# Second tile projected and normalised among the last value pages; experts of the first head chosen before the sample rows' normalisation

## The diff under test

1. TensorE runs both halves of tile 1's `w_out` product ahead of the last four value pages, one page in each half, where before half of the second product came after them. VectorE does norm2 of tile 1 directly behind that of tile 0, and the sample rows' attention values are fitted into its waits.
2. Of `w_query`, the first 256 columns are fetched as a transfer of their own (1 MB), waiting for all but two pages. Queries and scores of unit 0 are computed from them ahead of the sample rows' projection. `sub_keys` is fetched earlier.
3. VectorE does topk of unit 0 ahead of norm2 of the sample rows. The copy of the permuted indices for `expert_v` (`rows_picked(0)`) moves into the dot products of unit 0.
4. TensorE computes all eight queries of tile 0 first (each over 128 columns), then the same eight for tile 1 and the sample rows.
5. The gather order: in unit 0 the `expert_v` gathers begin at the 14th `expert_u` gather, and four of them follow in unit 1's loop; the halves of the `expert_v` ring change places.

Left out of the diff below are moved functions that stay the same, the page counter of `values` (now counted in pages), and waits whose counts follow from the new order.

```diff
 
 def v_col(s):
 
-    return (UR + (s + UR // 2) % UR) * DM
+    return (UR + s) * DM
 
 
 class Tally:
...
         GV = MOD[:, 2 * DM:5 * DM]
         KQN = W2[0:NB, :]
         EV = SN[0:NB, 2048:2560]
-        YP = LT[:, 512:1024], W2[:, 0:N]
+        YP = [R1[:, 4096 + N * e:4096 + N * (e + 1)] for e in range(2)]
         NS = SN[0:NB, 0:512]
 
         BI, BA, BO, BQ = 4, 11, 19, 21
-        SLOT = [0, 1, 2, 3] + [n % 2 for n in range(4, BQ)] + [3, 2]
+        SLOT = [0, 1, 2, 3] + [n % 2 for n in range(4, BQ)] + [2, 3]
         WQ_LATE = MOD[:, 0:4 * DM]
         SGATE, SSCALE, SSHIFT = RA[0:NB, 5 * DM:6 * DM], MOD[0:NB, 5 * DM:6 * DM], MOD[0:NB, 4 * DM:5 * DM]
         ADA = [(0, n) for n in range(4)] + [(1 + n // 4, BA + n) for n in range(8)]
...
                     ada(n, 1 + (n - BA) // 4, (n - BA) % 4)
                 if c in (8, 9):
                     weights(BO + c - 8, w_o, c - 8)
+                if c == 10:
+                    q.wait_ge(sems("kv_used"), KQ + 16)
+                    load(SKN.rearrange("p (s d) -> p s d", s=2), A["sub_keys"].rearrange("o s n d -> (o n) s d"), "sk_in")
                 if c == 9:
                     q.wait_ge(sems("ada_out"), 12)
                     q.dma_start(mods[:, 2 * DM:], MOD[0:NB + 1, 2 * DM:]).then_inc(sems("mods_out"), 16)
...
                     load(SSCALE, mods[0:NB, 4 * DM:5 * DM], "ln1_in")
             w_q = A["w_query"].rearrange("o (k p) n -> (o p) k n", p=P)
 
+            first = ring[:, SLOT[BQ], :].rearrange("p (k n) -> p k n", k=KT)
+            q.wait_ge(sems("kv_used"), 2 * KQ - 2)
+            load(first[:, :, 0:2 * P], w_q[:, :, 0:2 * P], "wq_first")
+            load(first[:, :, 2 * P:N], w_q[:, :, 2 * P:N], block_sem(BQ)[0])
             q.wait_ge(sems("kv_used"), 2 * KQ)
-            load(SKN.rearrange("p (s d) -> p s d", s=2), A["sub_keys"].rearrange("o s n d -> (o n) s d"), "sk_in")
-            for j in range(2):
-                weights(BQ + j, w_q, j)
+            weights(BQ + 1, w_q, 1)
             q.wait_ge(sems("h2_ready"), 2)
             load(SSHIFT, mods[0:NB, 3 * DM:4 * DM], "ln1_in")
             q.wait_ge(sems("cs_stored"), 32)
...
             q.wait_ge(sems("idx_ready"), 1)
             for k in range(UR):
                 gather_u(0, k)
+                if k in (2, 5):
+                    rsqrt(2)
             for k in range(UR, PK):
                 gather_u(0, k)
-                if k > UR:
-                    gather_v(0, k - UR - 1)
-            gather_v(0, UR - 1)
+                if k >= PK - 3:
+                    gather_v(0, k - PK + 3)
+            gather_v(0, 3)
             for n in range(LAST - 1):
                 q.wait_ge(sems("idx_ready"), n + 2)
                 for k in range(PK):
                     gather_u(n + 1, k)
-                    if n or k >= UR:
+                    if n == 0 and k < UR // 2:
+                        gather_v(0, UR // 2 + k)
+                    elif n or k >= UR:
                         gather_v(n, k)
             q.wait_ge(sems("idx_ready"), LAST + 1)
             for k in range(PK):
...
                     m = tr(bank[b0 + step * (k // 4)][:, (k % 4) * rows:(k % 4 + 1) * rows], H2[0:rows, t, k * P:(k + 1) * P])
                 E.op(m, "tail_mm")
 
-            def values_between(k):
-
-                if k == 5:
-                    values()
-
-            values()
+            def page_at(at):
+
+                def between(k):
+                    if k == at:
+                        values(1)
+                return between
+
             E.wait("kq_used", 2)
-            y_rows(1, 0, values_between)
-            y_rows(1, 1, None, range(0, 4))
-            values()
+            y_rows(1, 0, page_at(5))
+            E.op(y_rows(1, 1, page_at(0)), "y_mm")
+            values(4)
             h2_T(0)
             E.wait("smem_ready")
             for h in range(MH):
                 m = tr(bank[5][0:NB, h * P:(h + 1) * P], numS[:, h * 8:(h + 1) * 8])
             E.op(m, "smem_mm")
+            q.wait_ge(sems("sk_in"), 16)
+            for e in range(2):
+                m = tr(bank[7][:, e * P:(e + 1) * P], SKN[:, e * P:(e + 1) * P])
+            E.op(m, "tail_mm")
 
             E.wait("vo_ready")
             for e in range(2):
                 m = mm(bank[6][0:NB, :], cst[:, C_SUM + 8 * e:C_SUM + 8 * e + 8], VO[:, e, :],
                        start=(e == 0), stop=(e == 1))
             E.op(m, "gate_mm")
-            E.op(y_rows(1, 1, None, range(4, KT)), "y_mm")
-            q.wait_ge(sems("sk_in"), 16)
-            for e in range(2):
-                m = tr(bank[4][:, e * P:(e + 1) * P], SKN[:, e * P:(e + 1) * P])
-            E.op(m, "tail_mm")
-
+
...
+            E.wait("h2T_out")
+            q.wait_ge(sems("wq_first"), 16)
+            for c in range(2):
+                queries(c, bank[FIRST_BANK[c]], slice(0, P))
+            E.wait("h2T_out")
             E.wait("smem_ready")
-            E.wait("h2T_out", 2)
             mix_T(2, 4)
+            q.wait_ge(sems("q_out"), 2)
+            scores(0)
             E.wait("mixT_out")
             for j in range(2):
                 E.op(sample_parts(bank[6 + j], ring[:, SLOT[BO + j], :]), "tail_mm")
...
                 E.wait("mixT_out")
                 E.op(mm(bank[6 + j][0:NB, :], cst[:, C_SEL:C_SEL + NB], YP[j]), "y_mm")
 
...
             block_in(BQ)
-            for c in range(4):
-                if c >= 2:
+            E.wait("h2T_out")
+            for c in range(2, 8):
+                if c == 4:
+                    pick_rows(0)
+                    block_in(BQ + 1)
+                if c >= 4:
                     q.wait_ge(sems("q_out"), c - 1)
-                queries(c, bank[4 + c % 2], slice(0, P))
-                if c == 1:
-                    q.wait_ge(sems("q_out"), 2)
-                    scores(0)
-            q.wait_ge(sems("q_out"), 4)
-            h2_T(1)
-            scores(1)
-            E.wait("h2T_out")
+                queries(c, bank[FIRST_BANK[c]], slice(0, P))
+                if c == 4:
+                    q.wait_ge(sems("q_out"), 4)
+                    scores(1)
+            q.wait_ge(sems("q_out"), 8)
             h2_T(2)
             E.wait("h2T_out")
             for c in range(8):
-                if c == 4:
-                    block_in(BQ + 1)
                 if c >= 4:
-                    q.wait_ge(sems("q_out"), c + 1)
-                queries(c, bank[Q_BANK[c]], slice(P if c < 4 else 0, R))
+                    q.wait_ge(sems("q_out"), c + 5)
+                queries(c, bank[Q_BANK[c]], slice(P, R))
                 if c % 4 == 3:
                     used()
                     q.sem_inc(sems("v_slot_free"), UR // 2)
-                if c == 3:
-                    pick_rows(0)
 
             def late_queries(c):
 
                 if c % 4 == 0:
                     q.wait_ge(sems("wq_in"), 16 * (c // 4 - 1))
-                q.wait_ge(sems("q_out"), c + 3)
+                q.wait_ge(sems("q_out"), c + 7)
                 queries(c, bank[Q_BANK[c]], slice(0, R))
                 if c == 11:
                     E.sync()
...
                 E.wait("tail_mm")
                 h, e = c // 2, c % 2
                 new = bank[Q_BANK[c]]
-                if c < 4:
+                if c < 8:
                     E.op(a.activation(QT[:, h + PH + 1, e, :], new[:, P:2 * P], ACT.Copy))
                 else:
                     E.op(a.activation(QT[:, h:h + PH + 2:PH + 1, e, :], new[:, 0:SEQ].rearrange("p (t r) -> p t r", t=2), ACT.Copy))
                 for j in range(2):
                     E.op(a.activation(QT[:, PH, e, 64 * j + h * NB:64 * j + (h + 1) * NB], new[:, SEQ:R], ACT.Copy), "q_out" if j else None)
 
-            for c in range(4):
-                E.wait("tail_mm")
-                E.op(a.activation(QT[:, c // 2, c % 2, :], bank[4 + c % 2][:, 0:P], ACT.Copy), "q_out")
             h2T_out(1)
+            for c in range(2, 6):
+                first_query_out(c)
             h2_to_bank(0)
+            for c in range(6, 8):
+                first_query_out(c)
+            h2T_out(2)
             best(0)
-            h2T_out(2)
             for c in range(8):
                 query_out(c)
...
                     E.op(v.tensor_tensor(y[:, e * N:(e + 1) * N], bank[2 * e + t if t < 2 else 6 + e][sl, :], g1[:, e * N:(e + 1) * N], ALU.mult))
                 E.sync()
                 step(v.scalar_tensor_tensor(y, x, ALPHA, y, ALU.mult, ALU.add))
-                for src, dst, scale, shift, name in ((y, x, RA[sl, 2 * DM:3 * DM], RA[sl, 3 * DM:4 * DM], None),
-                                                     (x, h2, vec(1, SSCALE), vec(2, SSHIFT), "h2_ready")):
+                for turn, (src, dst, scale, shift, name) in enumerate(((y, x, RA[sl, 2 * DM:3 * DM], RA[sl, 3 * DM:4 * DM], None),
+                                                     (x, h2, vec(1, SSCALE), vec(2, SSHIFT), "h2_ready"))):
                     var = mv[sl, 2 * t + 1:2 * t + 2]
```

(123 more changed lines are left out.)

## What the kernel has to compute

```python
# adaLN: six vectors of 1024 per row from c
h = standardize(x) * (1 + sc1) + sh1
attn, mem = mixer(h @ w_in)          # sample rows read 128 pages of cache_k and 128 of cache_v
mixed = concat([attn * beta_attn, mem * beta_mlstm])
x = layer_norm(ALPHA * x + g1 * (mixed @ w_out), ln1_g, ln1_b)
h2 = standardize(x) * (1 + sc2) + sh2
# PEER: 8 heads, per row and head the best 16 of 128*128 experts
qry = h2 @ w_query                    # 1024 x 2048
half = qry . sub_keys                 # two halves of 128 keys
idx = top16(half1 + half2); g = softmax(best)
act = gelu(h2 . expert_u[idx])        # gathered rows of 1024 values
f = sum(g * act * expert_v[idx])
y = layer_norm(ALPHA * x + g2 * f, ln2_g, ln2_b)
```

## Baseline

| | before |
|---|---|
| median of three runs | 1117.0 us |
| profiled execution's own time | 1115.76 us |
| its span in the trace | 1113.8 us |
| busy: TensorE, VectorE, GpSimd, ScalarE | 857.8, 750.7, 629.0, 101.3 us |
| norm2 of tile 0 ends on VectorE (timeline) | 356.1 us |
| first dot product of the experts starts (chain of waits) | 414.3 us |
| window 390 to 400: DMA share, GB/s | 0.65, 233 |
| window 400 to 410: DMA share, GB/s | 0.16, 42 |
| window 450 to 600: DMA share, GB/s | 1.01, 399 |
| window 600 to 1114: DMA share, GB/s | 1.00, 398 |

### Its profile

One profiled execution on the slowest core, in us unless ns is written; L12 is line 12 of the kernel. 1 busy time (PEld: TensorE's weight loads), 2 busy tenths in 40 slices (PEclk: granted clock), 3 DMA queues, 4 the chain that ended last, 5 costly groups with the idle time before them and its releaser, 6 DMA issues.

```text
span 1113.8 us, 10117 instructions
## 1 busy us (share of the span) xinstructions
PE 857.8 (77%) x3007; PEld 312.1 (28%) x3007; DVE 750.7 (67%) x1708; ACT 101.3 (9%) x320; POOL 629.0 (56%) x608
## 2 busy tenths in 40 slices
PE   2799994687797964987888777777777777777776
PEld 0565633243422463322232111111111111111111
DVE  2367888444575679876675867776877766776754
ACT  0111112371100110000000000000000000000000
POOL 0045556940000037677677677777677777777772
PEclk9899996698899987899999899999999999999998
DMA  9979999689999559999999999999999999999995
GB/s 323 389 266 373 387 393 374 234 320 354 336 348 378 203 193 410 360 410 406 408 409 410 409 409 409 410 410 409 410 410 410 410 409 410 409 409 409 406 408 203
DMA packets 141629, 413.21 MB, mean 371 GB/s; under 512 B 14900, under 2 KB 21977, under 8 KB 138477
## 3 DMA queue, kind: packets, MB, share of 16 engines
q0 software_dynamic: 76608, 278.97, 63.2%
q1 hardware_dynamic: 49844, 110.13, 27.3%
q10 hardware_dynamic: 15122, 23.47, 6.0%
HBM read 406.18 MB, written 6.37 MB: 370 GB/s over the span
## 4 chain that ended last, share of the span: by engine, by line
DMA 39%; POOL 21%; DVE 12%; PE 11%; issue 9%; SPq 6%; ACT 2%; ACTq 0%; POOLq 0%; DVEq 0%; PEldq 0%
POOL ring L585 17%; DMA ring<-in_expert_v,vidx 15%; DMA ring<-in_expert_u,idx 12%; DMA ring<-in_cache_k 6%; PE bank L649 5%; PE bank L652 5%; SPq L462 4%; DVE ring L1913 4%; DMA ring<-in_cache_v 3%; DMA ring<-in_w_ada 3%; SPq L457 2%; DVE ra L1572 1%; POOL ht L551 1%; POOL mod L549 1%; PE bank L660 1%
## 5 line engine op out<-in xcount | busy, mean ns | idle before, releaser
L652 PE MATMUL bank<-ring,mix 128*32 128x512 f32 (+1 forms) x1088 | 460.7, 605 | 129.3 <-DMA ring<-in_expert_v,vidx 121.6
L1913 DVE CUSTOM_DVE_ANT_0 ring<-ring,bank 128x1024 f32<-128x1024 f32 x256 | 311.5, 1218 | 165.3 <-DMA ring<-in_expert_u,idx 163.9
L585 POOL DMA_INDIRECT ring<-in_expert_u,idx x264 | 251.2, 951 | 107.6 <-issue 63.8
L585 POOL DMA_INDIRECT ring<-in_expert_v,vidx x256 | 243.1, 950 | 85.0 <-issue 59.6
L652 PEld LDWEIGHTS bank<-ring,mix 128*32 128x32 f32 (+1 forms) x1088 | 88.7, 109 | 465.1 <-DMA ring<-in_expert_v,vidx 288.4
L541 POOL TENSOR_TENSOR ra<-ra 128x1024 f32<-128x1024 f32 x32 | 75.1, 2347 | 87.7 <-DVE ra L1572 87.7
L529 POOL TENSOR_TENSOR small<-small 128x1 f32<-128x1 f32 (+1 forms) x9 | 6.0, 670 | 167.8 <-DVE small L1823 141.1
L649 PE MATMUL bank<-ht,ring 128*128 128x264 f32 (+2 forms) x448 | 93.3, 371 | 8.0 <-ACT ht L1380 4.7
L1572 DVE TENSOR_TENSOR ra<-ring,bank 128x2048 f32<-128x2048 f32 x32 | 73.1, 2287 | 36.5 <-PE bank L649 19.5
L649 PE MATMUL bank<-ring,ht 128*128 128x512 f32 (+1 forms) x240 | 84.2, 630 | 2.5 <-ACT ht L1402 1.5
L649 PEld LDWEIGHTS bank<-ht,ring 128*128 128x128 f32 x448 | 79.3, 201 | 22.3 <-issue 5.7
(11 more groups left out here) (335 smaller groups left out, 730.5 us busy)
## 6 DMA issues: line engine op xcount, KB each, us to landing
ring<-in_cache_k SPq DMA_DIRECT2D x128, 256.0 KB, 8.6
ring<-in_cache_v SPq DMA_DIRECT2D x128, 256.0 KB, 6.1
ring<-in_w_ada SPq DMA_DIRECT2D x10, 2048.0 KB, 11.2
ring<-in_w_in ACTq DMA_DIRECT2D x5, 2048.0 KB, 14.8
ring<-in_expert_u,idx POOLq DMA_INDIRECT x264, 13.2
ring<-in_w_in SPq DMA_DIRECT2D x2, 2048.0 KB, 20.4
ring<-in_w_ada ACTq DMA_DIRECT2D x2, 2048.0 KB, 10.7
ring<-in_w_out SPq DMA_DIRECT2D x2, 2048.0 KB, 12.3
```

Of the source, the lines that this page charges most:

```text
L585: nc.gpsimd.indirect_dma_start(ring_t[:, to:to + DM], None, table, bass.IndirectOffsetOnAxis(index[:, at:at + 1], 0)).then_inc(sems(f"{rin ...
L652: return nc.tensor.matmul(out, lhsT, rhs, start=False, stop=False, skip_group_check=True)
L1913: E.op(v.tensor_tensor_reduce(out=u, in0=u, in1=h2, scale=1.0, scalar=0.0, op0=ALU.mult, op1=ALU.add, accum_out=w[:, k:k + 1]), "u_slot_free")
```

## Expected

The prediction took DMA to be the limit before and after the changed stretch, the end following from the gathers' start and holes. A first gather 25 us earlier less 5 us of holes gave 20 us: 1097 us, between 1090 and 1104.

## On the chip

Change in run time: -1.4%.

| | before | after |
|---|---|---|
| median | 1116.43 us (4 runs) | 1100.55 us (4 runs, 1098.86 to 1101.91) |
| ratio to before, 95% interval | | 0.9855, 0.9836 to 0.9875 |
| profiled execution, its span | 1115.76, 1113.8 us | 1101.35, 1099.5 us |
| norm2 of tile 0 starts | 344.2 us | 347.1 us |
| norm2 of tile 1 starts | 373.0 us | 363.2 us |

The account below looks back on a forecast made before the run.

Parts of the forecast that it names:

- the end follows from the start of the gathers: DMA: 520-odd gathers of 512 KB need 1.28 us each at 409 GB/s, so their start and holes set the end.
- norm2 of tile 1 starts at 356 us: VectorE: with tile 1 projected before the last pages, its norm2 follows tile 0's at about 356 instead of 373.0 us.
- the first gather 25 us earlier, the dot products 21 us earlier: Unit 0: topk runs from 372 to 382 us, the first gather starts 25 us earlier, dot products some 21 us earlier.
- 5 us of holes: Transfers after the first ring fills: about 4 us of holes in unit 0, 1 to 2 more around the `w_query` loads.
- the late `expert_v` gathers: Unit 0: `expert_v` held back until the 14th gather, named with the slow dot products for about 4 us of holes.
- the stated range: Whole kernel: 1097 us predicted, between 1090 and 1104 us.
- the prediction's own sum: Whole kernel: 25 us from the earlier first gather less 5 us of holes, a gain of 20 us.
- The forecast of slower by stalled `expert_v` rows: Unit 0: held-back `expert_v` rows stall its sum and both rings, kernel ends at 1120 us; slower given 0.03.

## Looking back

### Why the direction was right and the size nearly, and which steps were not

**The main cause.** The kernel went from 1116.43 to 1100.55 us because the transfers of expert rows get going sooner. The profiled execution of the kernel before had moved 151.8 MB by 460 us, that of the changed kernel 157.8 MB; the rest of the 413.2 MB goes at 399.8 and 399.5 GB/s, and 6.0 MB are 14.9 us at 400 GB/s, against 14.3 between the spans. In the kernel before, the first gather set the pace: from 407.2 us on GpSimd issued a gather every 1.24 us and waited for no dot product more than 0.3 us. It now starts at 388.6, 18.7 us sooner. What that is worth is set by the dot products, which start 13.4 us sooner (400.9 instead of 414.3). The ring for `expert_u` has eight slots, full by 401 us, and the ninth gather needs the first dot product. Unit 0 carries topk of unit 1 between its dot products, so a slot comes free every 1.8 us on average (eight in 14.4 us), and the gathers for unit 1 need that topk. So the later of the two sets the end: some 704 us after the first gather (703.5 and 704.2 in the two runs where gathers waited for no slot and not long for TensorE), or 698 to 699 us after the first dot product (697.9 to 698.8 in the three where they did, the changed kernel among them).

**Step: the end follows from the start of the gathers (failed for the changed kernel).** The prediction took 1.28 us of DMA for each gather and counted from the first one. That holds for the kernel before. With the fifth to eighth gather held back until just before the first dot product, a hole of some 7 us appeared in the transfers and the changed kernel took 1099.3 us, no more than without. With VectorE held for four idle operations and the gathers left alone it took 1104.9 us, 4.4 us more. With topk put back behind the sample's norm2 the first gather moved by 13.8 us but the time by 6.8 and the first dot product by 6.2. DMA is the limit from about 433 us on, yet between 401 and 421 us the limit of the changed kernel is the pace of unit 0 on VectorE.

**Step: norm2 of tile 1 starts at 356 us (failed, 7 us too early).** It was taken to follow norm2 of tile 0 at once. It waited 4.19 us for TensorE and started at 363.2. TensorE has the two halves of tile 1's product to do, 16 steps of two matmul records each: eight of them took 7.13 us in the trace, so both need about 14 us, from 347 to 363 with two pages between, all at a granted clock of 1.00 (2.4 GHz). The prediction left this product out of its sum. The Trainium skill says in "FP8 and Floating Point Precision", "TensorE Precision Notes", that true float32 takes four passes through the array. By an estimate from that, a step of 512 columns is 512 * 4 cycles, 0.85 us at 2.4 GHz; the trace is close with 0.89. Of the 7 us, 4.2 are this wait, and 2.9 arose earlier: norm2 of tile 0 itself started at 347.1 instead of 344.2.

**Step: the first gather 25 us earlier, the dot products 21 us earlier (both too much).** Measured 18.7 and 13.4. What is missing is the late start of norm2 of tile 1 for the most part (7 us), and for the dot products 1.0 us more because norm2 of the sample took 12.3 us instead of 11.3: GpSimd's reciprocal root for it now stands between gathers.

**Where the 13.4 us come from.** Norm2 of tile 1 starts 9.9 us sooner (373.0 to 363.2). The wait of 6.8 us for the index rows between topk and the dot products is gone, as is the wait of 2.1 us for the shift vector. The sample's attention values inside norm2 of tile 1 cost 4.5 us (15.9 us instead of 11.4), the longer norm2 of the sample 1.0. That is 18.8 - 5.5 = 13.3. The wait for the shift vector went because it now stands at the last step of the sample's norm2, and not ahead of it. The order of topk and norm2 alone moves no work off VectorE; it hides two waits. With topk last again VectorE waited 3.98 us for the sample's y and 4.62 us for the first gathered rows. On the second, the Trainium skill, "DMA: Bandwidth & Descriptors", "Anatomy of one DMA", gives about 2.0 us plus the bytes at 436 GB/s for a transfer from GpSimd, by an estimate 3.2 us for these 512 KB. The trace shows 4.7 from the gather's start to the dot product, and that is the number that counts.

**Step: 5 us of holes (near in size, in part by luck).** The first to the last gather took 4.2 us more than before. That is the balance of two terms. In the changed kernel the gathers lost some 7 us: the span ended 710.9 us after the first gather, where some 704 are enough when no gather waits for a slot. The prediction named the right place for this (dot products at about 2 us, gathers at 1.28) and did not see that this pace sets the end. Against it stands a gain that it did not name: the kernel before had a wait of 3.63 us at 449 us, for TensorE to free a slot of `expert_v`, and the longest such wait after is 0.8. Counted in slices, the transfers between 361 and 417 us fell 29 us short of 409 GB/s before (the prediction said 28, which its sum does not use) and 13 us after; the late `w_query` block filled the hole ahead of the gathers but for one slice of 36 GB/s at 378 us. The prediction also blamed the late `expert_v` gathers. With them placed sooner, from the tenth `expert_u` gather on, the kernel became 4.8 us slower: GpSimd stood 6.54 us at the first of them, for a slot that TensorE still needed for `w_query`.

That the time fell inside the stated range is due to its width: with norm2 of tile 1 starting 7 us later, the prediction's own sum would have been 13 us and the time 1104, its upper bound.

**Step not taken: what the rest of the change is worth.** With tile 1's product and topk both put back the kernel still took 1113.3 us, 3.7 us under the kernel before (ratio 0.9972, 0.9956 to 0.9989). In its trace the first gather starts 2.0 us sooner, mostly because the sample's norm2 no longer waits for the shift vector ahead of its first step, and the wait for an `expert_v` slot is 1.05 us instead of 3.63. The two make 4.6 us, less 1.0 us of longer waiting for the indices of unit 1, against 4.4 between the spans. The dot products start 4.4 us sooner there, 2.4 of it because the copy of the index rows has moved into them, but in neither kernel did a gather wait more than 0.3 us for a dot product. All this is read from the traces; neither the copy, nor the moved wait, nor the order of queries and gathers was run by itself.

**The forecast of slower by stalled `expert_v` rows** did not occur: GpSimd waited 1.1 us in all for TensorE to free slots of `expert_v` between 360 and 460 us, and the slices are at 408 GB/s or more from 433 us.

**What stays open.** The price of tile 1's early product is known only roughly. With it put back around the last pages the kernel took 1110.4 us, but its four runs spread from 1107.0 to 1113.2, and in the profiled one tile 0's norm2 was 1.3 us later than in the changed kernel and TensorE's clock lower. Which part of the edit shortened the wait for the `expert_v` slot from 3.63 us to under 1 is not shown. The delay of the dot products by idle operations has a wide interval (4.4 us by the medians, 5.6 by the ratios, each ratio known to 2 to 4 us); its trace supports it with 5.1 us of transfers lost.

### What to carry to other kernels

Where transfers fill a ring that a slower consumer empties, an earlier start of the transfers counts only until the ring is full; from there count from the consumer's first step and at its own pace. Work out both ends, from the first transfer and from the first consumption, and take the later one: a change can move the limit from one to the other, as here. Where DMA is the limit of the long stretch behind, the bytes moved when that stretch begins give each run's price. Before an item is moved on one engine, add up the work of the engine that feeds it: here the feeder's 14 us made the start 4.2 us later than a free VectorE alone would have. And a long wait, such as the 6.8 us of the copy, is worth only what lies between its end and the end of the next one: with it gone the dot products began 2.4 us sooner, held by the landing of the first rows.

### What the runs showed of the hardware

The stretch ahead of the change, where the code is nearly the same in all eight traces, did not take the same time: norm2 of tile 0 started between 343.4 and 349.5 us. TensorE's granted clock from 300 to 320 us was 0.80 of full speed in the kernel before and 0.50 to 0.72 in the seven others (a mean of the two levels, 1.2 and 2.4 GHz); the two latest starts (349.5 and 348.4) are those with 0.50 and 0.61, but 0.55 went with 345.6. So the clock alone does not explain it. The bytes moved by 335 us differ too, between 112.5 and 114.7 MB, which is 5.5 us at 400 GB/s. A single trace's absolute times carry such a shift, and starts are better compared as distances within a trace.
